# A two-layer diffusion backbone on eight cores: a gate tile inside the first attention unit, gate rows through DRAM, low parts and weight loads placed anew

### Which function is being tuned?

```python
for l in range(2):
    mod = silu(c) @ ada_w[l] + ada_b[l]            # shift, scale, gate; the same for the context (c_ctx)
    h = rmsnorm(x, norm_pre[l]) * (1 + scale) + shift
    if l == 0:   # retention (4 heads of 128, two directions) beside pooling, one input projection
        y = concat([head_layernorm(o_f + o_b) * silu(g_r), pool_mix(p) * silu(g_p)]) @ w_out
    else:        # differential attention, 8 heads of 2 x 64, 256 context + 2048 latent keys
        q, k, v, g = split(h @ w_in, 4)            # each 1024 columns; q and k with rotary positions
        a = softmax(q0 k0) - lam * softmax(q1 k1)
        y = (rmsnorm(a @ v, subln) * (1 - lam_init) * silu(g)) @ w_out
    x = x + gate * rmsnorm(y, norm_post[l])
```

### What was edited?

Four things. The second tile of pass 7 (own gates) is computed in three parts: weight chunks 0 and 1 before the stage barrier, chunks 2 to 4 after the first scores of attention's unit 0, chunks 5 to 7 after its second scores, into two other PSUM banks; its Silu and its scale by `subln` follow in unit 1. The gate rows go to DRAM and are loaded back broadcast over the partitions, in place of diagonal matrices, products with ones and copies. The low parts of more pieces are on VectorE: all of passes 4 and 6 and those from number 8 on in the block passes. In pass 1 the loads and splits of pass 2's pieces come at other tiles. Besides, retention's scaling of `pool_w` stands ahead of its loop.

```diff
-                        1: {1: (0,), 4: (1,), 7: (2,), 10: (3,), 13: (4,), 14: (5,), 15: (6, 7), 16: (8,)},
+                        1: {1: (0,), 3: (1,), 5: (2,), 7: (3,), 9: (4,), 11: (5,), 12: (6,), 13: (7,), 14: (8,)},
...
-                       1: {2: 0, 5: 1, 8: 2, 11: 3, 14: 4, 15: 5},
+                       1: {2: 0, 4: 1, 6: 2, 8: 3, 10: 4, 12: 5},
...
-            if p == BACK + 2:
-                return x % 2 == 0 or x >= 5
-            if p in (BACK, NP_ - 4) and x >= 8:
+            if p in (BACK + 2, NP_ - 3):
                 return True
-            if p == NP_ - 3:
-                return x % 2 == 0
+            if p in SEVEN and x >= 8:
+                return True
...
-            for g in range(len(GATES)):
-                e.tensor_tensor(diag[g].rearrange("p (k n) -> p k n", n=P),
-                                ident[:, :].unsqueeze(1).to_broadcast([P, KC, P]),
-                                gate_cols[:, g, :].unsqueeze(2).to_broadcast([P, KC, P]), ALU.mult).then_inc(s_diag, 1)
-
-        def pe_gate(e, g):
-
-            e.wait_ge(s_diag, g + 1)
-            ge(e, s_gate, g)
-            for b in range(2):
-                mm = e.matmul(gate_ps[:, b, :], ones[:, :], diag[g][:, b * HB:(b + 1) * HB], start=True, stop=True)
-            mm.then_inc(s_gate_ps, 1)
-
-        def act_gate(e, g):
-
-            e.wait_ge(s_gate_ps, g + 1)
-            e.activation(gate_post[:, g, :], gate_ps.rearrange("p b n -> p (b n)"), ACT.Copy).then_inc(s_gate, 1)
+        def sp_gate_store(e):
+
+            e.wait_ge(s_fin, FIN_STEPS)
+            for g in range(len(GATES)):
+                e.dma_start(gates[g].rearrange("(k p) -> p k", p=P), gate_cols[:, g, :],
+                            allow_slow_non_contiguous=True).then_inc(s_gate_st, 16)
+
+        def sp_gate_load(e):
+
+            e.wait_ge(s_gate_st, 16 * len(GATES))
+            for g in range(len(GATES)):
+                e.dma_start(gate_post[:, g, :], row_broadcast(gates[g])).then_inc(s_gate, 16)
...
+                    if p == NP_ - 2 and j == 1:
+                        pe_gate_tile(e, 0)
+                        continue
                     pe_tile(e, p, 2 * i + j, j, first, last and j == 1)
...
+        GATE_CHUNKS = (range(0, 2), range(2, 5), range(5, KC))
+        g_late = ps[:, 5:7, :]
+
+        def pe_gate_tile(e, part):
+
+            p, n = NP_ - 2, base(NP_ - 2) + 1
+            ks = GATE_CHUNKS[part]
+            if part == 0:
+                e.wait_ge(s_sum, sums_done(NP_ - 4, PAIRS - 1, "C21"))
+                e.wait_ge(s_split, 2 + n + 1)
+            for b in range(2):
+                if part == 0 and b:
+                    e.wait_ge(s_yTs, base(p, keeps_T))
+                for k in ks:
+                    hi, lo = wh(p, k), wl(p, k)
+                    for a, w in ((a_hi[1], hi), (a_hi[1], lo), (a_lo[1], hi)):
+                        mm = e.matmul(g_late[:, b, :], a[:, k, :], w[:, half(b)],
+                                      start=(k == 0 and a is a_hi[1] and w is hi),
+                                      stop=(k == KC - 1 and a is a_lo[1]))
+            if part == 1:
+                mm.then_inc(s_w_free, 1)
+            if part == 2:
+                mm.then_inc(s_mm, 1)
+
+        def act_gate_tile(e):
+
+            p = NP_ - 2
+            e.wait_ge(s_y, base(p) + 1)
+            e.wait_ge(s_mm, 2 + base(p) + 2)
+            e.activation(t_cos[:, :], g_late.rearrange("p b n -> p (b n)"), ACT.Silu).then_inc(s_y2, 1)
...
+                    if p == BACK and (m, i) == (0, 3):
+                        sp_gate_store(e)
+                    if p == BACK and (m, i) == (3, 3):
+                        sp_gate_load(e)
...
@@ dve_ret
             e.memset(fwd_state[:, 0], 0.0).then_inc(s_f_S, 1)
+            e.wait_ge(s_rc, 96)
+            e.tensor_tensor(pool_w[:, :, :], pool_w[:, :, :], pool_scale.rearrange("p (g n) -> p g n", n=P),
+                            ALU.mult).then_inc(s_f_w, 1)
...
@@ pe_att body
+                if u == 0:
+                    pe_gate_tile(e, 1)
                 turn_4()
...
                 else:
                     turn_0()
+                if u == 0:
+                    pe_gate_tile(e, 2)
...
@@ act_att body
                     exps(u - 1, 1 - j, 1)
+                if u == 1:
+                    act_gate_tile(e)
...
@@ dve_att body
                     bias(u, j, 0)
+                if u == 1:
+                    dve_main(e, NP_ - 2, 1, 0, 1, True)
```

More of the change, by code:

```diff
@@ L237, in build @@
     x1 = dram("x1", (T, D))
+    gates = dram("gates", (len(GATES), D))
     kT1 = dram("kT1", (AH, P, 2, T))
@@ L506, in build @@
         s_fin = sem("s_fin")
-        s_diag = sem("s_diag")
-        s_gate_ps = sem("s_gate_ps")
+        s_gate_st = sem("s_gate_st")
         s_gate = sem("s_gate")
@@ L1000, in build @@
         mod_junk = x_in[:, 0, :]
-        diag = [t_cos, x_in[:, 1, :], t_sin]
-        gate_ps = tp_ps[1]
         def mod_streams(l, part):
@@ L1076, in dve_mod_end @@
                 step(e.tensor_tensor(gate_cols[:, g, :], gate_cols[:, g, :], npost[:, l, :], ALU.mult))
+        FIN_STEPS = 3 + 2 * len(GATES)
+        def sp_gate_store(e):
+            e.wait_ge(s_fin, FIN_STEPS)
             for g in range(len(GATES)):
-                e.tensor_tensor(diag[g].rearrange("p (k n) -> p k n", n=P),
-                                ident[:, :].unsqueeze(1).to_broadcast([P, KC, P]),
-                                gate_cols[:, g, :].unsqueeze(2).to_broadcast([P, KC, P]), ALU.mult).then_inc(s_diag, 1)
-        def pe_gate(e, g):
-            e.wait_ge(s_diag, g + 1)
-            ge(e, s_gate, g)
-            for b in range(2):
-                mm = e.matmul(gate_ps[:, b, :], ones[:, :], diag[g][:, b * HB:(b + 1) * HB], start=True, stop=True)
-            mm.then_inc(s_gate_ps, 1)
-        def act_gate(e, g):
-            e.wait_ge(s_gate_ps, g + 1)
-            e.activation(gate_post[:, g, :], gate_ps.rearrange("p b n -> p (b n)"), ACT.Copy).then_inc(s_gate, 1)
+                e.dma_start(gates[g].rearrange("(k p) -> p k", p=P), gate_cols[:, g, :],
[4 more added lines that the diff above has]
+                e.dma_start(gate_post[:, g, :], row_broadcast(gates[g])).then_inc(s_gate, 16)
         s_b_in = [sem(f"s_b_in{j}") for j in range(2)]
@@ L1140, in sp_back_load @@
                 e.wait_ge(s_mod, MOD_COLUMNS)
-            if i == 0 and j == 1:
-                e.wait_ge(s_gate_ps, 2)
             c = back_step(i, j)
@@ L1166, in pe_back @@
             ge(e, s_b_S, m)
-            if m == 0:
-                e.wait_ge(s_gate, len(GATES))
             e.wait_ge(s_b_k, m + 1)
@@ L1442, in sp_pass @@
                 sp_att_early(e, 0)
-            if not (keeps_T(q) and p + 1 in SEVEN):
+            if not (keeps_T(q) and p + 1 in SEVEN) and p != NP_ - 2:
                 sp_store(e, p, nt - 1, 1)
@@ L1669, in body @@
                             act_weights(e, p + 1, c)
-                    act_main(e, p, L, i, j, first)
+                    if not (p == NP_ - 2 and j == 1):
+                        act_main(e, p, L, i, j, first)
                     if not short(p):
@@ L1808, in body @@
                             rows_low(e, p + 1, 0, 2)
-                    dve_main(e, p, L, i, j, first)
+                    if not (p == NP_ - 2 and j == 1):
+                        dve_main(e, p, L, i, j, first)
                     if p == MOD_PASS:
@@ L1963, in sp_diff_load @@
                     e.wait_ge(*weights_done(BACK, x))
-            if n == DIFFS + 1:
-                e.wait_ge(s_gate_ps, 1)
             if n in (2 * DIFFS, 2 * DIFFS + 1):
@@ L2330, in hook @@
             return L if rest == 0 and 0 <= L < NT else None
-        GATE_AFTER = [(0, 2), (0, 3), (0, 4)]
         def sp_seven(e, p):
@@ L2424, in act_seven @@
                         act_weights(e, r, x)
-                    if p == BACK and (m, i) in GATE_AFTER:
-                        act_gate(e, GATE_AFTER.index((m, i)))
                     if p == BACK and hook(m, i) is not None:
@@ L2454, in dve_seven @@
             if p == BACK + 1:
-                e.wait_ge(s_gate, len(GATES))
+                e.wait_ge(s_gate, 16 * len(GATES))
             for m in range(PAIRS):
@@ L2543, in pe_seven @@
                     pe_product(e, p, m, i)
-                    if p == BACK and (m, i) in GATE_AFTER:
-                        pe_gate(e, GATE_AFTER.index((m, i)))
                     L = hook(m, i)
@@ L2782, in body @@
                     ins.then_inc(s_f_qd, 1)
[L2783 to L2786, removed]
                 if has(a, 2, NT + 2):
@@ L2958, in build @@
         s_pv = sem("s_pv")
-        s_o1, O1 = s_diag, len(GATES)
+        s_o1, O1 = s_gate_st, 16 * len(GATES)
         s_osq, OSQ = s_c_rows, 2
@@ L3018, in sp_att_weights @@
             if c is not None:
+                if c == 0:
+                    e.wait_ge(s_mm, 2 + base(NP_ - 1))
                 if c >= 2:
@@ L3062, in sp_att @@
             v(0)
```

(15 more changed lines are left out.)

### What does the profiler show before the change?

How to read it: one execution, slowest core, us unless ns; L and a number is a source line. 1 busy time by engine, 2 the same in 40 slices (tenths; PEclk the granted TensorE clock), 3 DMA queues, 4 the chain that set the end, 5 groups by cost and what they waited for, 6 DMA issues and landing times.

```text
span 1700.6 us, 22792 instructions; the slowest of 8 cores (1678.7 to 1700.6 us)
## 1 busy us (share of the span) xinstructions
PE 1611.4 (95%) x8229; PEld 1345.1 (79%) x8229; DVE 1190.1 (70%) x1835; ACT 635.7 (37%) x1037; POOL 517.9 (30%) x478
## 2 busy tenths in 40 slices
PE   6999999999899999889899989999999999899997
PEld 1778888888778888889788868888878887688886
DVE  5876663666677775978788886566596668479972
ACT  2422222111344322434434343333342224368872
POOL 0435344000122311433312123444310003058863
PEclk9999999999999999999999999999999999889999
DMA  9788886768776977999546567887767524766631
GB/s 290 210 234 240 248 226 212 240 203 236 240 232 217 289 252 229 278 307 293 169 147 216 174 190 223 230 236 234 214 199 231 161 86 120 234 212 217 223 131 50
DMA packets 190753, 364.47 MB, mean 214 GB/s; under 512 B 14385, under 2 KB 96433, under 8 KB 190641
## 3 DMA queue, kind: packets, MB, share of 16 engines
q1 hardware_dynamic: 184882, 351.49, 67.7%
q10 hardware_dynamic: 5184, 9.44, 1.5%
q0 software_dynamic: 576, 2.10, 0.4%
HBM read 245.00 MB, written 117.96 MB: 213 GB/s over the span
## 4 chain that ended last, share of the span: by engine, by line
PE 76%; DVE 8%; DMA 7%; ACT 3%; issue 2%; SPq 2%; POOL 0%; ACTq 0%; POOLq 0%; DVEq 0%
PE ps L1865 31%; PE ps L2138 27%; PE ps L3161 2%; PE ps L3174 2%; PE ps L3162 2%; PE ps L3133 2%; DMA x_in_s<-in_x_all 2%; DMA w_land<-w_diff 1%; DMA a_raw<-hT 1%; PE ps L2898 1%; PE ps L1847 1%; ACT prob L3242 1%; PE ps L1171 1%; PE ps L1837 1%; DMA ada<-in_ada_shift 1%
## 5 line engine op out<-in xcount | busy, mean ns | idle before, releaser
L1865 PE MATMUL ps<-w_hi,a_hi 128*128 128x512 f32 x928 | 295.0, 399 | 17.6 <-DVE a_lo L1714 10.1
L2138 PE MATMUL ps<-w_hi,a_hi 128*128 128x512 f32 x756 | 299.7, 396 | 7.6 <-DVE a_lo L2100 2.6
L2138 PE MATMUL ps<-w_hi,a_lo 128*128 128x512 f32 x756 | 295.9, 391 | 0.0
L2138 PE MATMUL ps<-w_lo,a_hi 128*128 128x512 f32 x756 | 295.7, 391 | 0.0
L1865 PE MATMUL ps<-w_hi,a_lo 128*128 128x512 f32 x928 | 289.4, 393 | 0.0
L1865 PE MATMUL ps<-w_lo,a_hi 128*128 128x512 f32 x928 | 288.9, 393 | 0.0
L1865 PEld LDWEIGHTS ps<-w_hi,a_hi 128*128 128x128 f32 x928 | 172.1, 191 | 54.2 <-issue 21.9
L1865 PEld LDWEIGHTS ps<-w_lo,a_hi 128*128 128x128 f32 x928 | 176.1, 190 | 37.7
L1865 PEld LDWEIGHTS ps<-w_hi,a_lo 128*128 128x128 f32 x928 | 176.1, 190 | 37.5
L2138 PEld LDWEIGHTS ps<-w_hi,a_hi 128*128 128x128 f32 x756 | 143.1, 189 | 39.8 <-issue 7.8
L2195 DVE TENSOR_TENSOR y_out<-y_out,ps 128x512 f32<-128x512 f32 x189 | 129.3, 684 | 55.3 <-PE ps L2138 33.8
(11 more groups left out here) (254 smaller groups left out, 2620.4 us busy)
## 6 DMA issues: line engine op xcount, KB each, us to landing
x_in_s<-in_x_all SPq DMA_DIRECT2D x36, 512.0 KB, 7.1
kT<-yT SPq DMA_DIRECT2D x36, 512.0 KB, 4.8
k_st<-kT SPq DMA_DIRECT2D x16, 1152.0 KB, 10.5
hT<-a_raw SPq DMA_DIRECT2D x34, 512.0 KB, 4.0
a_raw<-hT SPq DMA_DIRECT2D x34, 512.0 KB, 7.8
a_more<-hT SPq DMA_DIRECT2D x20, 512.0 KB, 6.1
qk<-y_out SPq DMA_DIRECT2D x18, 512.0 KB, 6.6
vg<-y_out SPq DMA_DIRECT2D x18, 512.0 KB, 9.5
```

The costliest lines, as they stand in the source:

```text
L1865: mm = e.matmul(y_ps[j][:, b, :], a[:, k, :], w[:, b * HB:(b + 1) * HB], start=(k == 0 and a is a_hi[j] and w is hi), stop=(k == KC - 1 an ...
L2138: mm = e.matmul(to, a[:, k, :], w[:, k, :], start=(k == 0 and x == 0), stop=(k == 3 and x == 2))
```

### What were the times without the change?

| what | value |
|---|---|
| time of the kernel, median of 3 runs | 1692.62 us (1690.13 to 1726.18) |
| the profiled execution: time, span of its slowest core | 1702.43 us, 1700.6 us |
| spans of the 8 cores | 1678.7 to 1700.6 us |
| TensorE busy | 1611.4 us (95%) |
| VectorE, ScalarE, GpSimd busy | 1190.1 (70%), 635.7 (37%), 517.9 us (30%) |
| chain of waits, by engine | TensorE 76%, VectorE 8%, DMA 7%, ScalarE 3% |
| one tile of 48 products 128x512 in an ordinary pass (a piece of the chain) | 10.93 us |
| low part of a weight piece on GpSimd, mean | 2491 ns |
| TensorE waiting for ScalarE's exponentials (L3161), whole run | 12.6 us in 11 waits, the longest 4.4 us |

### What was predicted before the run?

TensorE, busy 95% of the span, was taken as the bound, leaving only its gaps, surplus work and lost clock to win. Terms of 9.5 + 6 + 3.5 + 0 = 19 us off 1692.6 gave 1674 us, range 1664 to 1687 us.

### Did it help?

Change in run time: +1.2%.

The kernel after takes 1714.11 us (median of 4 runs, 1711.67 to 1743.77), the kernel before 1691.42 us in the same comparison: a ratio of 1.012 with a 95% interval of 1.0076 to 1.0165. It is slower by some 20 us, clear of the noise and under 2%. In some executions, of any kernel here, the cores of one die or of both show a lower granted clock and the time is longer (the 1743.77 us above), so ratios leave these out, and where few others are left the cores at the higher clock are compared. The profiled execution took 1713.94 us, and its slowest core, core 2, spans 1711.9 us.

A forecast was written before the change was run, and what follows sets the result against it.

The forecast's parts named there:

- the three products with ones leave pass 2, a credit of 6 us: In pass 2, dropping three products with ones frees 9.1 us of TensorE, of which 6 us are taken as gain.
- the ways to the other side: Low parts and gate-row stores delay pass starts by 5 us or so, the filled unit delays its exponentials: about 1705 us.
- Hiding 7 us of the split tile: In attention's first unit, 36 of the gate tile's 48 products, 8.2 us, fill TensorE's idle time: about 7 us hidden.
- winning 2 to 4 us of clock: In attention's first unit, scores run nearer full clock than 0.61 with gaps filled: 2 to 4 us, less the Silu.
- The two gaps of 4.39 and 2.57 us: TensorE's idle times before the change at the two places in attention's first unit that take the 36 products.
- Of the longest wait of 5.2 us, 3.5 us won by placing the loads anew: Weights of the second pass come in earlier, so the last tile's wait of 5.2 us shrinks by 3.5 us.
- A charge of 1.5 us and a credit of 1.5 us for the low parts: Low parts on VectorE cost 1.5 us before pass 4 and win 1.5 us elsewhere, where GpSimd is late: net 0.

### Why was the prediction wrong?

**Outcome and main cause.** Forecast were 1674 us and a range of 1664 to 1687 us; measured were 1714 us, 1.2% slower than before. The cause is the store of the three gate rows to DRAM element by element. With the gate rows spread as before and all else of the change kept, the kernel took 0.9931 of the time before (three runs of 1677 to 1681 us), so this part costs some 32 us; alone in the kernel before, it gave 1.0168. With the same 12 KB stored in 384 pieces of 32 bytes in place of 3072 of 4 bytes (the rows are then in another order than the reference wants), the changed kernel took 1681.81 us in one run, and TensorE's waits behind the stores in pass 2 fell from between 22.2 and 27.5 us on the eight cores to between 0.5 and 2.8 us.

**The step that failed: the three products with ones leave pass 2, a credit of 6 us.** It counted what was removed from TensorE and gave the replacement no price. The stores did stand in the prediction, among the ways to the other side, as a delay of 5 us or so at the starts of passes and without a row behind it; for all of these ways together it named 1705 us. The trace shows them inside pass 2 and prices them: three issues held the queue for 15.18 us and landed after 26.8 us (median), while the DMA moved 12 GB/s. Behind them in the same queue stood the loads of the backward recurrence. A recurrence step stands between the block products in TensorE's program, and in the trace no block product starts until the step before it has its input, though they need nothing of it: 9.26 and 15.38 us at two steps. Between 480 and 520 us TensorE was busy 17.8 us, and its mean granted clock was 0.74 and then 0.57 of the full 2.4 GHz, where 0.5 is the lower of its two levels, 1.2 GHz. Pass 2 took 227.9 us in place of 193.1 (medians of the eight cores).

The broadcast loads of the rows, 1.5 MB for each core, seem to cost a second wait. TensorE waits once more for the recurrence, 7.1 to 10.1 us in the changed kernel, and with the stores in whole pieces still 6.4 to 9.6 us on seven cores (3.3 us on the eighth), each time until 22.8 to 27.2 us after the first of these loads is issued; with the gate rows spread as before there is no such wait. That the loads cause it is read from its place, and no run moved them. The 6 us of credit were not won even with whole pieces: the changed kernel then took 1681.81 us, against 1677 to 1681 us with the products with ones in place.

The Trainium skill, in "DMA: Bandwidth & Descriptors", section "Rules for kernel authors", says that a strided last dimension "lowers to one descriptor per element" and is to be rearranged. The trace agrees: packets under 512 B rose from 14385 to 17553, by 3168, beside 3072 elements stored. The section "Issuing engines are not separate DMA queues" of the same page of the Trainium skill says that the DMAs of all issuing engines run on the same 16 DMA engines, and that several issuing engines save only the time of issuing; by that, another issuing engine would have freed only the 15 us of issue time. No run here shows it.

**Hiding 7 us of the split tile and winning 2 to 4 us of clock, together 9.5 us: right in kind, too large.** The two gaps of 4.39 and 2.57 us were filled, and the clock of the 26 us up to the first weighted sum rose from 0.61 to 0.78. But the scores now came before their q had been stored to DRAM and loaded back, and waited 5.40 us for it (3.75 us with the tile alone, and 0.69 us more inside the tile's first part). The prediction read only the waits that were there; the transfer behind them was nearly as late. With the tile alone the traces show 4.2 us gained on one core and 4.1 us by the median of the eight, and the time is 1.0021 with an interval from 0.9964 to 1.0078, so a gain of 9.5 us (0.9944) is ruled out and one of 4 us is neither shown nor ruled out.

**Of the longest wait of 5.2 us, 3.5 us won by placing the loads anew: about right on the slowest core.** The wait for the last tile's low part is gone there; the longest of its kind is 1.5 us, a difference of 3.7 us. On the seven other cores the wait was 1.2 to 4.4 us, and the last 14 tiles of pass 1 shrank by 2 us in the median of the eight (157.3 to 155.2 us).

**A charge of 1.5 us and a credit of 1.5 us for the low parts: the charge right, the credit too small.** Before pass 4 the VectorE is as busy as it was (22.06 of 26 us in both kernels), and the wait there rose from 5.8 to 6.9 us, a charge of 1.1 us. The credit stands in two passes with block products: pass 3 fell from 182.7 to 178.8 us and pass 5 from 180.2 to 175.7 us (medians of the eight cores), together 8.4 us, so 7.3 us net. Of the 4.5 us in pass 5, 2.65 us are one wait for `a_lo` near its end, which is gone. With low parts, loads and `pool_w` alone pass 5 is as short, while pass 3 is so on two of four cores; the time fell by 9.4 us there, without an interval.

**The sum.** Without the gate rows the forecast's terms were 9.5 + 3.5 + 0 = 13 us, and the kernel without them gained 0.7%, 12 us. That agreement is luck: the tile gave 5 us less than forecast and the low parts 7 us more, and the two errors of size nearly cancel. The miss of 40 us is mostly one term, from 6 us gained to some 32 us lost.

### What carries over to other kernels?

Price a transfer by its pieces as well as its bytes, and look at what stands behind it in the queue and who needs that: the way through DRAM with 12 KB stored by elements cost some 32 us, where the products they replaced, with their wait, held TensorE for some 9 us. Where a transposed row has to go through DRAM, keeping each partition's elements together takes the cost of the stores away; the reordering then has to be done elsewhere, which no run here tried. Read a wait on all eight cores before giving it a size: with the rows stored in whole pieces one core waited 3.7 us in pass 2 and the seven others 9.0 to 11.3 us. Before work is moved into an idle gap, look for the next input that will be waited for once the gap closes; here it was q's way through DRAM.

### What did the runs show of the hardware that was not expected?

- 3072 pieces of 4 bytes in three stores landed 25.1 to 33.1 us after their issue, beside other traffic, and the third issue alone held the queue for 13.8 us; 384 pieces of 32 bytes landed in 4.8 us in the changed kernel, with 1.46 us of issue, and in 5.3 us in the kernel before (medians).
- While they drained, a load of 512 KB took 22.9 us (median) to land, against 6.5 us for the same kind of load at the same stage before.
- After TensorE had been idle for 9.26 us (to 486.83 us), its granted clock was 0.74 in the window of 480 to 500 us and 0.57 in the next, which had 15.38 us of idle time; it was 1.00 from 520 to 580 us. From 580 to 600 us, with 8.62 us of idle time, it was 0.74 again.
